# Two modulation pieces and eight down projections moved behind the second tile's products, with moved buffers, sums and loads

## The edit

Five things move. (1) In the step (g, t) = (0, 1) of the first network, pieces 4 and 5 and the eight down projections of (0, 0) stood inside the step; they now stand behind its four products, and ten products whose result nobody reads stand ahead of the step ("wake"). (2) The sum of the norm (1, 4) stands two value projections later, its scaling in tile 2. (3) Two of the four buffers vst move, and head 1's keys and queries wait for the first two stores alone. (4) The loads of three projection weights go from ahead of the attention to behind its first unit of prompts. (5) The norm (2, 0) is summed by eight matmuls in place of GpSimd's additions; and where a step scales four chunks of a norm, each chunk's scaling stands ahead of the down projections of its quarter instead of behind them.

```diff
@@ -25,7 +25,7 @@
 SLOTS = (0, 2, 6)
 HOME = (4, 0, 1, 2, 3)
 
-ADDED = [(1, 0), (1, 1), (1, 2)] + [(2, t) for t in range(5)] + [(3, t) for t in range(4)]
+ADDED = [(1, 0), (1, 1), (1, 2)] + [(2, t) for t in range(1, 5)] + [(3, t) for t in range(4)]
 
 
 COLS = ((0, 24), (9, 31), (25, 31), (41, 23))
@@ -177,8 +177,9 @@
             plan.append(("wo", t, dc))
             if nm:
                 scale(*nm, range(dc, dc + 1))
-            if sq and dc in (0, 2):
-                squares(*sq, range(2 * dc, 2 * dc + 4))
+            at0 = 0 if sq in ADDED else 2
+            if sq and dc in (at0, at0 + 2):
+                squares(*sq, range(2 * (dc - at0), 2 * (dc - at0) + 4))
         if sq:
             norm(*sq)
 
@@ -220,9 +221,12 @@
             if not first:
                 todo = [(*key, dc) for key in pend for dc in range(NCH)]
                 pend = []
+            late = []
             if ph == 0 and (g, t) == (0, 1):
                 pend = [todo[8][:2]]
-                todo = todo[:8]
+                late, todo = todo[:8], []
+
+                plan.append(("wake", 10))
             if ph == 2 and (g, t) in ((0, 1), (0, 2)):
                 out_proj(t + 2, nm=(2, 3) if t == 2 else None)
             for q in range(4):
@@ -231,9 +235,6 @@
                 plan.append((what, ph, g, t, j))
                 if q == 3 and t == 4 and g + 2 < NG:
                     plan.append(("ld_gu", ph, g + 2))
-                if ph == 0 and (g, t, q) == (0, 1, 0):
-                    for piece in (4, 5):
-                        ada(piece)
                 if ph == 0 and g > 0 and q == 3 and (t == 1 or (t == 3 and g in (2, 4))):
                     ada(6 + len([1 for p in u_ada if p >= 6]))
                 if sq and sq not in ADDED and q < 2:
@@ -246,6 +247,8 @@
                     norm(*sq)
                 if (ph, g, t) == (0, 1, 0) and q == 1:
                     norm(0, 1)
+                if nm and len(nm) == 3:
+                    scale(*nm[:2], range(nm[2] + q, nm[2] + q + 1))
                 n = len(todo) // 4
                 for i, (g1, t1, dc) in enumerate(todo[n * q:n * q + n]):
                     down(ph, g1, t1, dc)
@@ -253,12 +256,15 @@
                         scale(*nm, range(2 * q + i, 2 * q + i + 1))
                 if nm and not todo:
                     scale(*nm, range(2 * q, 2 * q + 2))
-                elif nm and len(nm) == 3:
-                    scale(*nm[:2], range(nm[2] + q, nm[2] + q + 1))
                 if (ph, g, t) == (0, 1, 0) and q >= 2:
                     scale(0, 1, range(4 * q - 8, 4 * q - 4))
             if (ph, g, t) == (0, 0, 0):
                 squares(0, 1)
+            if late:
+                for piece in (4, 5):
+                    ada(piece)
+                for key in late:
+                    down(ph, *key)
             pend.append((g, t))
         if ph == 0:
             squares(1, 3)
@@ -279,13 +285,14 @@
     for t in range(NT):
         if t == 1:
             squares(1, 4)
-            norm(1, 4)
         for b in range(4):
             proj("vn", 0, 4 * t + b)
-            if t == 0 and b == 1:
-                norm(1, 3)
-            if t < 2 and b >= 2:
-                scale(1, 3 + t, range(4 * b - 8, 4 * b - 4))
+            if t < 2 and b == 1:
+                norm(1, 3 + t)
+            if t == 0 and b >= 2:
+                scale(1, 3, range(4 * b - 8, 4 * b - 4))
+            if t == 2 and b < 2:
+                scale(1, 4, range(4 * b, 4 * b + 4))
         proj("qn", 0, t)
         proj("kn", 0, t)
 
@@ -451,7 +458,7 @@
         osb = put("osb", [128, 2, 2, 512], F32, R0 + 66560)
         kvst = [rstd[:, 2, :], put("kvst", [128, 512], F32, R0 + 74752)[:]]
 
-        vst = [put(f"vst{i}", [128, 512], F32, R0 + 56320 + 2048 * i) for i in range(4)]
+        vst = [put(f"vst{i}", [128, 512], F32, R0 + (56320, 58368, 20480, 22528)[i]) for i in range(4)]
         band = put("band", [128, 3, TILE], BF16, R0 + 110592)
         ropet = put("ropet", [128, 4, 512], F32, R0 + 102400)
         vn = put("vn", [128, 20, 512], BF16, R0 + 92160)
@@ -574,6 +581,9 @@
                             mm = e.matmul(pm[:, jj, :], wv[:, k, jj * 128:(jj + 1) * 128], scT[:, k, :], start=(k == 0),
                                           stop=(k == 7), skip_group_check=True)
                     mm.then_inc(ps_full[u.b], 1)
+                elif what == "wake":
+                    for _ in range(p[1]):
+                        e.matmul(banks[4], ones_b[:], hT[:, 0, tsl(0)], start=True, stop=True)
                 elif what == "st":
                     ph, t = p[1:]
                     u = u_st[ph, t]
@@ -785,7 +795,8 @@
                 e.wait_ge(ps_full[u.b], u.full)
                 if n < 4:
                     if n == 0:
-                        e.wait_ge(d_spill[4], 16)
+                        for d in d_spill:
+                            e.wait_ge(d, 16)
                         e.wait_ge(tm_full, 2 * NT * NCH)
                     buf = vst[n][:]
                 else:
@@ -993,8 +1004,8 @@
 
                             old = steps[steps_end[0, i - 2] - 1]
                             e.wait_ge(o_full, old.unit + 1)
-                        if i == 1 and t == 0:
-                            for d in d_st:
+                        if i in (1, 2) and t == 0:
+                            for d in d_st[2 * i - 2:2 * i]:
                                 e.wait_ge(d, 16)
                         dst = (qn if name == "qn" else kn)[i % 2][:, tsl(t)]
                         if t == 4:
@@ -1124,9 +1135,6 @@
                 e.dma_start(out=cks[:].rearrange("p c n -> p (c n)"), in_=ck_sw).then_inc(d_ck, 16)
                 e.dma_start(out=cvs[:].rearrange("p m n -> p (m n)"), in_=cv_sw).then_inc(d_cv, 16)
                 bias_load(1)
-                e.dma_start(out=w_qs[:].rearrange("p k n -> p (k n)"), in_=wq_sw).then_inc(d_wsk, 16)
-                e.dma_start(out=w_ks[:].rearrange("p k n -> p (k n)"), in_=wk_sw).then_inc(d_wqn, 16)
-                e.dma_start(out=w_vs[:].rearrange("p k n -> p (k n)"), in_=wv_sw).then_inc(d_wvs, 16)
                 qk_load(2)
 
 
@@ -1162,6 +1170,9 @@
                     if s.br == 0 and s.t == 4:
                         if s.c == 0:
                             qk_load(3)
+                            e.dma_start(out=w_qs[:].rearrange("p k n -> p (k n)"), in_=wq_sw).then_inc(d_wsk, 16)
+                            e.dma_start(out=w_ks[:].rearrange("p k n -> p (k n)"), in_=wk_sw).then_inc(d_wqn, 16)
+                            e.dma_start(out=w_vs[:].rearrange("p k n -> p (k n)"), in_=wv_sw).then_inc(d_wvs, 16)
                         if s.c < 2:
                             bias_load(s.c + 2)
                         if s.c == 1:
```

## What the kernel has to compute

```python
def macaron_layer(x, mod, mixer, norm_ffn1, f1_gate, f1_up, f1_down, norm_mix, norm_ffn2, f2_gate, f2_up, f2_down):
    sh1, sc1, gt1, shm, scm, gtm, sh2, sc2, gt2 = (mod[:, i, None, :] for i in range(N_MOD))
    x = x + 0.5 * gt1 * swiglu(modulate(x, norm_ffn1, sh1, sc1), f1_gate, f1_up, f1_down)
    y, aux = mixer(modulate(x, norm_mix, shm, scm))
    x = x + gtm * y
    x = x + 0.5 * gt2 * swiglu(modulate(x, norm_ffn2, sh2, sc2), f2_gate, f2_up, f2_down)
    return x, aux
# mod = silu(cond) @ w_ada + b_ada, nine vectors of 1024; modulate = rmsnorm(x, g) * (1 + scale) + shift
# swiglu(h) = (silu(h @ w_gate) * (h @ w_up)) @ w_down, 1024 -> 2816 -> 1024
# mixer = neighbourhood attention (8 heads, relative bias) and windowed attention (rotary, sink),
#         merged by sigmoid gates and one output projection; keys and values of the prompts are outputs
```

## Baseline

| | us |
|---|---|
| median of 3 runs | 1928.7 (1926.91 to 1929.9) |
| the profiled execution, its own time | 1928.22 |
| its span on the slowest core | 1926.7 (cores: 1917.5 to 1926.7) |
| TensorE busy | 1801.0 (93%) |
| VectorE busy | 1207.9 (63%) |
| ScalarE busy | 642.4 (33%) |
| GpSimd busy | 253.2 (13%) |

### One profiled run, no edit

How to read it: one execution, slowest core, us unless ns; L and a number is a source line. 1 busy time by engine, 2 the same in 40 slices (tenths; PEclk the granted TensorE clock), 3 DMA queues, 4 the chain that set the end, 5 groups by cost and what they waited for, 6 DMA issues and landing times.

```text
span 1926.7 us, 30956 instructions; the slowest of 8 cores (1917.5 to 1926.7 us)
## 1 busy us (share of the span) xinstructions
PE 1801.0 (93%) x10116; PEld 816.7 (42%) x10116; DVE 1207.9 (63%) x1710; ACT 642.4 (33%) x943; POOL 253.2 (13%) x256
## 2 busy tenths in 40 slices
PE   2899999999999898998887999999999999999996
PEld 1344444444444343444333444444444444444442
DVE  1387666666667835666775443456776666666689
ACT  2562111111114645774777222235521111111144
POOL 1000000000003200115442000033200000000033
PEclk9899999999999999999998999999999999999998
DMA  9943324333112554242211411071021111111114
GB/s 185 226 93 55 70 41 74 59 55 55 34 34 88 137 113 84 54 87 59 75 56 42 95 19 32 17 197 44 1 55 34 21 25 34 34 34 34 34 45 175
DMA packets 21784, 130.28 MB, mean 68 GB/s; under 512 B 2560, under 2 KB 3968, under 8 KB 12672
## 3 DMA queue, kind: packets, MB, share of 16 engines
q0 software_dynamic: 12672, 74.63, 22.6%
q1 hardware_dynamic: 8960, 53.68, 7.8%
HBM read 178.67 MB, written 23.59 MB: 105 GB/s over the span
## 4 chain that ended last, share of the span: by engine, by line
PE 81%; DVE 5%; issue 5%; DMA 4%; ACT 4%; POOL 1%; another core or an unknown queue 0%; DVEq 0%; ACTq 0%; POOLq 0%; SPq 0%
PE ps L604 37%; PE ps L557 20%; PE ps L620 18%; DMA wslot<-f1w 3%; PE ps L751 2%; PE ps L709 2%; DVE tmpn L1041 1%; ACT sqb L878 1%; DVE xT L979 1%; DMA nv_na<-vst 1%; DVE tmpn L956 1%; PE ps L590 1%; DVE xT L950 1%; PE ps L574 0%; ACT L831 0%
## 5 line engine op out<-in xcount | busy, mean ns | idle before, releaser
L604 PE MATMUL ps<-hT,wslot 128*128 128x512 bf16 x3520 | 840.0, 382 | 15.2 <-DMA wslot<-f1w 7.9
L979 DVE SCALAR_TENSOR_TENSOR xT<-ps,scal,xT 128x512 f32<-128x512 f32 x880 | 619.0, 744 | 196.6 <-PE ps L620 196.0
L604 PEld LDWEIGHTS ps<-hT,wslot 128*128 128x128 bf16 x3520 | 346.0, 98 | 440.0 <-issue 30.8
L620 PE MATMUL ps<-actb,wslot 128*128 128x512 bf16 x1760 | 456.1, 380 | 10.8 <-DVE actb L968 4.2
L849 ACT ACTIVATE sgb<-ps 128x512 f32<-128x512 f32 x220 | 130.9, 595 | 798.7 <-PE ps L604 798.5
L620 PEld LDWEIGHTS ps<-actb,wslot 128*128 128x128 bf16 x1760 | 168.9, 98 | 224.0 <-issue 28.5
L968 DVE TENSOR_TENSOR actb<-ps,sgb 128x512 bf16<-128x512 f32 x220 | 151.8, 690 | 160.4 <-PE ps L604 156.7
L557 PE MATMUL ps<-hT,w_g 128*128 128x512 bf16 x640 | 145.4, 380 | 0.0
L1062 DVE TENSOR_TENSOR tmpn<-ps,tmpn 128x512 f32<-128x512 f32 x80 | 55.3, 692 | 121.6 <-PE ps L557 121.6
L875 ACT ACTIVATE sqb<-tmpn 128x1024 bf16<-128x1024 f32 (+4 forms) x104 | 96.7, 948 | 76.5 <-DVE tmpn L1041 58.8
L839 ACT ACTIVATE hT<-tmpn,scal 128x512 bf16<-128x512 f32 x120 | 83.7, 718 | 90.3 <-DVE tmpn L956 89.9
(11 more groups left out here) (102 smaller groups left out, 1206.0 us busy)
## 6 DMA issues: line engine op xcount, KB each, us to landing
adas<-w_ada POOLq DMA_DIRECT2D x17, 1024.0 KB, 11.4
wslot<-f1w POOLq DMA_DIRECT2D x11, 1024.0 KB, 9.4
wslot<-f2w POOLq DMA_DIRECT2D x11, 1024.0 KB, 8.1
xT<-x_fm SPq DMA_DIRECT2D x5, 2048.0 KB, 17.5
scrX<-xT SPq DMA_DIRECT2D x5, 2048.0 KB, 7.2
xT<-scrX SPq DMA_DIRECT2D x5, 2048.0 KB, 13.3
csT<-c_cs SPq DMA_DIRECT2D x16, 512.0 KB, 3.8
y_fm<-xT SPq DMA_DIRECT2D x8, 1024.0 KB, 3.9
```

The source lines that it names most:

```text
L604: mm = e.matmul(banks[u.b], wv[:, c, j * 128:(j + 1) * 128], hT[:, c, tsl(t)], start=(c == 0), stop=(c == 7))
L620: mm = e.matmul(banks[u.b], wdv[:, j, dc * 128:(dc + 1) * 128], actb[k % 3][:, j, :], start=(j == 0), stop=(j == G - 1))
L979: e.scalar_tensor_tensor(xT[:, HOME[t], dc, :], banks[u.b], scal[:, ph, 2, dc, kind(t):kind(t) + 1], xT[:, HOME[t], dc, :], ALU.mult, ALU. ...
```

## Timing with the edit

The edit saved 0.61% of the run time.

| | before | after |
|---|---|---|
| median, us | 1929.08 | 1917.78 |
| ratio | | 0.9939 (95%: 0.992 to 0.9959) |
| profiled span, slowest core, us | 1926.7 | 1917.5 |
| median span of the eight cores, us | 1923.7 | 1911.5 |
| TensorE busy, us | 1801.0 | 1790.0 |

A forecast was written before the change was run, and what follows sets the result against it. TensorE was taken as the limit nearly everywhere (93% busy). Minus 1 (second tile), minus 3.5 (mixer start), minus 7 (first head) and plus 1.5 (sum) made minus 10 us: 1928.7 to 1919, range 1912 to 1926.

The forecast's parts named there:

- The second tile: First network, step (0, 1): the wait for the fifth piece's weights goes, waits for a shared bank come; 1 us gained.
- The norm of tile five: Mixer start: two value projections fill the 3.93 us wait of the sum for tile five; minus 3.5 us.
- The first head's keys: First attention head: TensorE's 6.06 us wait behind keys goes nearly wholly, and slow matmuls with it; minus 7 us.
- The sum on TensorE: Tile one's third-stage sum, norm (2, 0): seven more matmuls, plus 1.5 us; the wait for GpSimd behind it stays.
- The prediction's way to be slower: Second tile's bank waits cool the clock (plus 5 us) and later bias tables hold the first head: 1934 us; slower, chance 0.04.

## Afterwards

### Why the prediction was right, and where its terms were off

The forecast was 1919 us; 1917.8 us was measured, a gain of 11.3 us where 10 were forecast. **The main cause is the start of the mixers.** With that part alone (the later norm, the moved buffers with two stores waited for, the moved loads) the kernel before went from 1929.4 to 1920.3 us, 9.1 of the 11.3 us. Its larger half is the move of three weight loads (1.5 MB): alone it took 6.6 us off (1930.0 to 1923.4), and putting the loads back into the changed kernel cost 4.4 us.

**The second tile: right that it gives little.** The change is named after this part, and the prediction gave 1 us to it, because the waits for the shared bank and VectorE's pace would take back what the weights' wait gave. With the two modulation pieces and the eight down projections back in their old places and the idle products left out, the changed kernel took 1916.9 us, no more than with this part. In the trace the next step came 1.6 us later, although a wait of 5.3 us and a mean clock of 0.70 instead of 0.85 had returned. A wait and a slow clock cost only what the engines behind them can't absorb: in the changed kernel the eight down projections in a row took 5.39 us, since VectorE needed 5.97 us for its eight additions, and two waits for the shared bank, 2.12 and 0.42 us, came new (the prediction had 2.1 and about 1). The idle products were not tried apart from the rest.

**The norm of tile five: right.** Two value projections were to fill a wait of 3.93 us, for 3.5 us. The wait fell to 0.48 us, and the stage from the first value projection to the first score became 4.2 us shorter, median of eight cores. It kept this gain in the changed kernel with the loads put back, too (58.2 us).

**The first head's keys: the effect right, its size and its reason off.** TensorE stood behind keys whose buffer waited for the stores of the prompt's values. The prediction had two reasons why this would end, two stores waited for instead of four, and 1.5 MB of loads less beside them, and priced them together at 7 us. The stage became 4.9 us shorter. Two stores alone give nothing that the timed runs show: with all four waited for, the changed kernel took 1916.8 us. The loads do it: moved alone in the kernel before they brought a store's landing from 13.2 to 6.6 us, removed the wait on all eight cores and took 6.6 us off, close to the 7. In the whole change less is left of this, because the earlier norm also brings the stores forward, beside the large packets of the bias table: they took 12.6 us to land, VectorE still waited 2.3 to 5.6 us for them on the eight cores, and on the slowest core the slow matmuls that were to go stayed (4.81 us for 15). So the norm's gain and the loads' gain don't add up in full, which the prediction had not counted. Its rows were also those of the slowest core, where TensorE waited 6.06 us; on the eight cores it waited 1.1 to 6.1 us.

**The sum on TensorE: its matmuls right, the clock behind it left out.** For one norm of the second network TensorE now does the sum that GpSimd did. Seven more matmuls were to cost 1.5 us, with the next wait for GpSimd unchanged. That wait did stay (2.67 and 2.68 us), but the stretch from the output projection to the second network's second step became 3.1 us longer. The sum was not tried alone, but the five kernels with it all have 54.8 us there, and the three without it 51.7 to 52.2. The cores of the kernel before show two parts: five had full clock around that wait and took 51.7 us; three had a stretch at 1.2 GHz granted right behind it and took 53.4 us. In the changed kernel seven of eight cores have that stretch, and in four other kernels with this sum all 32; they take about 54.8 us. So the matmuls cost 1.4 us (53.4 to 54.8), as priced, and the clock 1.7 us, which the prediction put at nothing. Why the clock falls there nearly always with this sum was not tried.

**Left out: the order of scaling and down projections.** Where a step scales four chunks of a norm, the change puts each chunk's scaling ahead of the down projections of its quarter. The prediction did not count this part of the diff. With the old order put back alone, the changed kernel took 1921.7 us against 1917.8, 3.9 us more; the intervals of the two ratios overlap, but the stages show the loss in the same three places. The products of the fifth tile waited 1.43 us for a normalised chunk and with the new order do not; the first network's last groups became 2.4 us shorter and the end behind the last product 1.9 us. My reading, argued and not tested apart, is that VectorE's queue is full there, and a chunk scaled ahead of the down projections reaches ScalarE, and so TensorE, sooner. That the omission did no harm to the number is luck: by the stages, the terms that the prediction counted come to 7.1 us (1.1, 4.2 and 4.9 less 3.1) and not 10, and the three places of the order bring 5.6 us.

The prediction's way to be slower had two parts. The first, that the waits for the bank cool the clock for the crowded down projections, did come: on all eight cores they ran in part at 1.2 GHz (on the slowest core the granted clock was 1.00 from 79.0 to 84.5 us, ahead of the waits, and 0.78 from 84.5 to 92.3 us). It did not cost the 5 us that it was priced at, since VectorE set the pace there; and over the whole step the clock rose. The second, bias tables in place of the stores as what the first head waits for, did not: no wait for a bias table appeared. Its 1934 us is the time before plus 5; with the prediction's own terms for the norm (minus 3.5) and the sum (plus 1.5) it would have been about 1932.

### What to carry to other kernels

Look at what else is in the DMA queues, and in packets of what size, when a small store or load is on the critical path: a load that is needed only some heads later is best issued later, and here this did more than waiting for fewer transfers. Two gains at the same place need not add up: one can move a transfer into the traffic that the other had cleared away. Price a wait by the median of all cores and by what the engine behind it can absorb, and go through a diff part by part, its reorderings too: a line that only swaps two issues was worth more than the part that the change is named after.

### What the runs showed of the hardware

Two DMA queues that both have work shared the engines by packets, not by bytes: 417 packets each in 10 us, 1.30 MB for one and 0.76 MB for the other. Stores in packets of 2 KB moved 0.02 MB per us beside packets of 13 KB, 0.04 beside 8 KB, 0.12 beside 2 KB and 0.37 with next to nothing beside them. With the same four stores of 256 KB, the median landing on the slowest core was 6.6, 13.2 or 20.0 us, by what lay in the other queue when they were issued.

A stretch at 1.2 GHz granted behind a wait of 2.7 us made the same stage 53.4 us long on three cores, where the five cores at full clock took 51.7 us.
